# Layer-1 keys and values cut into pieces and moved; expert matrices fetched whole

**Profiler page.** How to read it: one execution, slowest core, us unless ns; L and a number is a source line. 1 busy time by engine, 2 the same in 40 slices (tenths; PEclk the granted TensorE clock), 3 DMA queues, 4 the chain that set the end, 5 groups by cost and what they waited for, 6 DMA issues and landing times.

```text
span 1740.6 us, 17899 instructions
## 1 busy us (share of the span) xinstructions
PE 1582.1 (91%) x7312; PEld 926.1 (53%) x7312; DVE 686.8 (39%) x1065; ACT 341.1 (20%) x530; POOL 88.2 (5%) x118
## 2 busy tenths in 40 slices
PE   6999999999999988989869998999599998998994
PEld 5879876864443333333358877867343443333331
DVE  3666344241332322323465267145423332332236
ACT  3233341101111111111121222240011111111110
POOL 3000000110000000000010001001000000000000
PEclk9999999999999999999979999999599999999997
DMA  8324411579999999999832222213699999999993
GB/s 270 127 73 170 145 49 49 203 270 394 420 421 420 420 421 421 420 420 421 351 121 97 97 97 73 97 66 156 246 420 421 420 420 420 420 420 420 421 421 134
DMA packets 95411, 490.48 MB, mean 282 GB/s; under 512 B 10064, under 2 KB 10144, under 8 KB 46176
## 3 DMA queue, kind: packets, MB, share of 16 engines
q1 hardware_dynamic: 86896, 468.74, 66.8%
q0 software_dynamic: 8432, 20.55, 3.5%
HBM read 491.35 MB, written 6.29 MB: 286 GB/s over the span
## 4 chain that ended last, share of the span: by engine, by line
PE 60%; SPq 17%; DMA 15%; DVE 4%; issue 2%; ACT 1%; DVEq 0%; POOLq 0%
PE ps L692 29%; SPq L614 17%; DMA ring<-in_w_dram 14%; PE ps L975 12%; PE ps L1004 6%; PE ps L788 2%; PE ps L1021 2%; PE ps L855 2%; PE ps L878 2%; PE ps L797 2%; PE ps L734 1%; PE ps L1022 1%; PE ps L956 1%; DVE xs L1391 1%; PE ps L910 1%
## 5 line engine op out<-in xcount | busy, mean ns | idle before, releaser
L975 PE MATMUL ps<-ring,area_b 128*64 128x512 f32 x1664 | 377.7, 599 | 48.2 <-DMA ring<-in_w_dram 46.7
L975 PEld LDWEIGHTS ps<-ring,area_b 128*64 128x64 f32 x1664 | 117.8, 137 | 290.6 <-issue 229.5
L1670 DVE TENSOR_TENSOR area_a<-area_a,ps 64x512 f32<-64x512 f32 x64 | 69.4, 1084 | 449.0 <-ACT area_a L1244 449.0
L1004 PE MATMUL ps<-ring,area_a 128*64 128x512 f32 x800 | 178.4, 595 | 0.6 <-ACT area_a L1248 0.6
L1371 DVE TENSOR_TENSOR w_lo<-ring,w_hi 128x2048 fp32r<-128x2048 f32 x50 | 112.4, 2287 | 121.2 <-ACT w_hi L1134 120.9
L1690 DVE TENSOR_TENSOR xs<-xs,ps 128x512 f32<-128x512 f32 x240 | 151.1, 682 | 14.1 <-PE ps L1022 12.4
L1244 ACT ACTIVATE area_a<-ps 64x512 f32<-64x512 f32 x64 | 37.9, 592 | 538.1 <-PE ps L975 538.1
L1677 DVE SCALAR_TENSOR_TENSOR y_lo<-ps,gate_of,y_hi 128x512 fp32r<-128x512 f32 x64 | 48.0, 750 | 203.0 <-ACT y_hi L1253 203.0
L1134 ACT ACTIVATE w_hi<-ring 128x2048 fp32r<-128x2048 f32 x50 | 93.0, 1910 | 112.3 <-PE ps L692 105.7
L1004 PEld LDWEIGHTS ps<-ring,area_a 128*64 128x64 f32 x800 | 56.1, 137 | 108.6 <-issue 107.9
L1021 PE MATMUL ps<-y_hi,selector 128*128 128x512 f32 x256 | 110.4, 431 | 2.3 <-DVE xs L1690 2.2
(11 more groups left out here) (211 smaller groups left out, 1676.1 us busy)
## 6 DMA issues: line engine op xcount, KB each, us to landing
ring<-in_w_dram SPq DMA_DIRECT2D x308, 1024.0 KB, 26.1
area_x<-in_w_dram SPq DMA_DIRECT2D x52, 1024.0 KB, 26.3
area_kv<-in_w_dram SPq DMA_DIRECT2D x24, 1024.0 KB, 26.6
ring<-in_w_in_odd_dram SPq DMA_DIRECT2D x6, 2048.0 KB, 8.0
ring<-in_wk_x_dram SPq DMA_DIRECT2D x4, 2048.0 KB, 8.0
ring<-in_wv_x_dram SPq DMA_DIRECT2D x4, 2048.0 KB, 8.0
ring<-in_wq_x_dram SPq DMA_DIRECT2D x4, 2048.0 KB, 7.9
ring<-in_wo_x_dram SPq DMA_DIRECT2D x4, 2048.0 KB, 7.9
```

The lines of the kernel that those rows point to most:

```text
L975: mm = pe.matmul(dst[half * SLOTS:(half + 1) * SLOTS, :], xgt[:, k, b * SLOTS:(b + 1) * SLOTS], w[:, half * 2048 + q * HID:half * 2048 + ( ...
L1004: mm = pe.matmul(dsts[h][b * SLOTS:(b + 1) * SLOTS, :], hidt[b][:, 2 * part + q, :], w[:, at_col:at_col + HALF], start=(part == 0 and q == ...
L1670: dve.tensor_tensor(hid[b].rearrange("s (q p) -> s p q", q=4), silu_sb.rearrange("s (p q) -> s p q", q=4), ps[SLOTS:P, H_BANKS[b], :].rear ...
```

**Old kernel.**

- time, median of 3 runs: 1740.61 us (1738.13 to 1742.69)
- the profiled execution, its own time: 1742.73 us
- span of its profile: 1740.6 us
- TensorE (PE) busy: 1582.1 us, 91%
- VectorE (DVE) / ScalarE (ACT) / GpSimd (POOL) busy: 686.8 / 341.1 / 88.2 us
- mean DMA rate: 282 GB/s, 490.48 MB
- chain that ended last: PE 60%, SyncE's queue 17%, DMA 15%, DVE 4%

**Task.**

```python
def memory_cross_attn(x, mem, wq, wk, wv, wo):
    q = (x @ wq).reshape(B, S, N_XHEADS, XHEAD_DIM)
    k = (mem @ wk).reshape(B, M, N_XHEADS, XHEAD_DIM)   # needs mem only, not x
    v = (mem @ wv).reshape(B, M, N_XHEADS, XHEAD_DIM)   # needs mem only, not x
    ...
def expert_block(args):                                  # for each expert
    xblk, e = args
    hid = jax.nn.silu(xblk @ w1[e]) * (xblk @ w3[e])     # w1, w3: 1024 x 512
    return hid @ w2[e]                                   # w2: 512 x 1024
...
for l in range(DEPTH):
    mix = even_mixer(x, ...) if l % 2 == 0 else odd_mixer(x, ...)
    x = layer_norm(ALPHA * x + mix, ln_g[l, 0], ln_b[l, 0])
    xa = memory_cross_attn(x, mem, wq_x[l], wk_x[l], wv_x[l], wo_x[l])
    x = layer_norm(ALPHA * x + xa, ln_g[l, 1], ln_b[l, 1])
    ff = hierarchical_moe(x, wr_group[l], ..., w1[l], w3[l], w2[l])
    x = layer_norm(ALPHA * x + ff, ln_g[l, 2], ln_b[l, 2])
```

**Change tried.** Tiles of the expert loop become whole matrices, one load of 2 MB each (w1 and w3 of the first expert, w1 and w3 of the second, w2 of the first, w2 of the second). The semaphore for half products goes; a product now waits for both of its matrices and frees both slots when it ends. The layer-1 keys go in four pieces: one before the rank, two between rank and slot table, one behind the slot table. The values' first half is one more tile in the ring, fetched ahead of pair 6's, with its two products before and behind the first hidden product of pair 6. Their second half goes to a fixed slot, fetched behind the last expert matrix, with its two products in the layer norm's stretch before layer 1. VectorE makes the low parts of layer 1's first weight tile behind that layer norm and no more ahead of it. The rest of the diff follows the order of the drains.

```diff
@@ -109,6 +111,8 @@
         stream.append(("area", slot, last))
 
     def moe_tiles(l, p, js):
+        if l == 0 and p == V_PAIR:
+            stream.append(("turn", ("v", 1, 0), ("v", 1, 0, MT - 1)))
         for j in js:
             stream.append(("moe", ("moe", l, p, j), None))
 
@@ -123,7 +127,11 @@
 
         x_jobs(0)
         for p in range(PAIRS):
+            if l == 0 and p == V_PAIR:
+                job_at(BX, "v", 1, 0, 0)
             job_at(BHA, "H", l, p, 0)
+            if l == 0 and p == V_PAIR:
+                job_at(BX, "v", 1, 0, 1)
             if p == 0:
                 job_at(BC0, "gate_table", l)
...
@@ -184,29 +194,28 @@
         area_free(AREA_X, "route", l, TT - 1)
         xt_jobs(3 * l + 2, [2])
         job("route", l, 2)
-        if l == 0:
-            k_tile(1, 0)
         xt_jobs(3 * l + 2, [3])
         job("route", l, 3)
         if l == 0:
-            k_tile(1, 1)
-            moe_tiles(l, 0, (0, 1))
+            for c in range(2):
+                k_tile(1, c)
+            k_job(1, 0, 0)
         job("rank", l)
         if l == 0:
-            v_tile(1, 0)
-            moe_tiles(l, 0, (2, 3))
+            k_job(1, 0, 1)
+            k_job(1, 1, 0)
         job("table", l)
         if l == 0:
-            v_tile(1, 1)
-            moe_tiles(l, 0, (4, 5))
-        else:
-            moe_tiles(l, 0, range(PAIR_TILES))
-        for p in range(1, PAIRS):
+            k_job(1, 1, 1)
+        for p in range(PAIRS):
             moe_tiles(l, p, range(PAIR_TILES))
         moe_jobs(l)
         stream.append(("rest", ("rest", l), None))
         if l + 1 < DEPTH:
-            xt_jobs(3 * l + 3, range(TT))
+            stream.append(("kept", ("v", 1, 1), ("v", 1, 1, MT - 1)))
+            for m in range(MT):
+                job_at((turn[0] + 2 * TT - MT) % BANKS, "v", 1, 1, m)
...
         if kind == "moe":
             l, p, j = name[1:]
-            slot = SLOT_ORDER[l][(PAIR_TILES * p + j) % len(SLOT_ORDER[l])]
+            slot = SLOT_ORDER[l][turns[l] % len(SLOT_ORDER[l])]
+            turns[l] += 1
             free = release[slot]
-            landed[slot] += 32
-            if j % 2 == 0:
-                release[slot] = ("mid", MID_FILLS * (PAIRS * l + p) + j // 2 + 1)
-            else:
-                release[slot] = ("filled", (("H", l, p, 0), ("H", l, p, 1), ("Y", l, p, 1))[j // 2])
+            landed[slot] += 16
+            release[slot] = ("filled", (("H", l, p, 0), ("H", l, p, 1), ("Y", l, p, 1))[j // 2])
+        elif kind in ("turn", "kept"):
+            slot = V_SLOT
+            if kind == "turn":
+                slot = SLOT_ORDER[0][turns[0] % len(SLOT_ORDER[0])]
+                turns[0] += 1
+            free = release[slot]
+            landed[slot] += 16
+            release[slot] = ("filled", last)
...
-            def expert_part(w, l, e, k, part):
-
-                rows_of = w[l, bass.ds(e, 1)].rearrange("o (p k) n -> p (o k n)", k=k)
-                return rows_of[:, part * 2048:(part + 1) * 2048]
-
             def load_moe(l, place_, j, a, b, signal):
 
-                first, second = ((w1, a, 8), (w3, a, 8)), ((w1, b, 8), (w3, b, 8))
-                third = ((w2, a, 4), (w2, b, 4))
-                for n, (w, e, k) in enumerate((first, second, third)[j // 2]):
-                    sp.dma_start(place_[:, n * 2048:(n + 1) * 2048], expert_part(w, l, e, k, j % 2)).then_inc(signal, 16)
+                w, e, k = ((w1, a, 8), (w3, a, 8), (w1, b, 8), (w3, b, 8), (w2, a, 4), (w2, b, 4))[j]
+                sp.dma_start(place_, w[l, bass.ds(e, 1)].rearrange("o (p k) n -> p (o k n)", k=k)).then_inc(signal, 16)
 
...
-                if kind in ("split", "whole"):
+                if kind in ("split", "whole", "turn", "kept"):
                     slot, _, free = tile_slots[name]
                     wait_free(free)
                     sp.dma_start(tile_view(slot, KD), source[name]).then_inc(landed[slot], 16)
...
-            def keys(l, c):
+            def key_piece(l, c, j):
                 w = weights("k", l, c)
-                for j in range(2):
-                    dst, done = begin("k", l, c, j)
-                    for m in range(2):
-                        n = 2 * j + m
-                        for k in range(KD):
-                            mm = pe.matmul(dst[:, m * MEM:(m + 1) * MEM], w[:, k, n * P:(n + 1) * P], memt[:, k, :],
-                                           start=(k == 0), stop=(k == KD - 1))
-                    mm.then_inc(done, 1)
-
-            def values(l, c):
+                dst, done = begin("k", l, c, j)
+                for m in range(2):
+                    n = 2 * j + m
+                    for k in range(KD):
+                        mm = pe.matmul(dst[:, m * MEM:(m + 1) * MEM], w[:, k, n * P:(n + 1) * P], memt[:, k, :],
+                                       start=(k == 0), stop=(k == KD - 1))
+                mm.then_inc(done, 1)
+
+            def value_piece(l, c, m):
                 w = weights("v", l, c)
-                for m in range(MT):
-                    dst, done = begin("v", l, c, m)
-                    for k in range(KD):
-                        mm = pe.matmul(dst, memt[:, k, m * P:(m + 1) * P], w[:, k, :], start=(k == 0), stop=(k == KD - 1))
-                    mm.then_inc(done, 1)
+                dst, done = begin("v", l, c, m)
+                for k in range(KD):
+                    mm = pe.matmul(dst, memt[:, k, m * P:(m + 1) * P], w[:, k, :], start=(k == 0), stop=(k == KD - 1))
+                mm.then_inc(done, 1)
...
                 dst = take(at_, "H", p, b)
-                for part in range(2):
-                    w = tile_of(2 * b + part)
-                    for q in range(4):
-                        k = 4 * part + q
-                        for half in range(2):
-                            mm = pe.matmul(dst[half * SLOTS:(half + 1) * SLOTS, :], xgt[:, k, b * SLOTS:(b + 1) * SLOTS],
-                                           w[:, half * 2048 + q * HID:half * 2048 + (q + 1) * HID],
-                                           start=(k == 0), stop=(k == KD - 1))
-                    if part == 0 and not at_.ahead:
-                        mm.then_inc(mid_filled, 1)
+                w = [tile_of(2 * b + half) for half in range(2)]
+                for k in range(KD):
+                    for half in range(2):
+                        mm = pe.matmul(dst[half * SLOTS:(half + 1) * SLOTS, :], xgt[:, k, b * SLOTS:(b + 1) * SLOTS],
+                                       w[half][:, k * HID:(k + 1) * HID], start=(k == 0), stop=(k == KD - 1))
                 mm.then_inc(*at_.fills("H", p, b))
...
-                dsts = [take(at_, "Y", p, h) for h in range(2)]
-                for part in range(2):
-                    w = tile_of(4 + part)
-                    for h in range(2):
-                        for q in range(2):
-                            for b in range(2):
-                                at_col = b * 2048 + q * D + h * HALF
-                                mm = pe.matmul(dsts[h][b * SLOTS:(b + 1) * SLOTS, :], hidt[b][:, 2 * part + q, :],
-                                               w[:, at_col:at_col + HALF],
-                                               start=(part == 0 and q == 0), stop=(part == 1 and q == 1))
-                        if part:
-                            mm.then_inc(*at_.fills("Y", p, h))
-                    if part == 0 and not at_.ahead:
-                        mm.then_inc(mid_filled, 1)
+                w = [tile_of(4 + b) for b in range(2)]
+                for h in range(2):
+                    dst = take(at_, "Y", p, h)
+                    for q in range(4):
+                        for b in range(2):
+                            mm = pe.matmul(dst[b * SLOTS:(b + 1) * SLOTS, :], hidt[b][:, q, :],
+                                           w[b][:, q * D + h * HALF:q * D + (h + 1) * HALF], start=(q == 0), stop=(q == 3))
+                    mm.then_inc(*at_.fills("Y", p, h))
 
             def back_to_tokens(at_, p, ns):
 
@@ -1027,7 +1020,11 @@
                 gathered_rows(at_, 0, 1)
                 for p in range(PAIRS):
                     tile_of = lambda j: main_tile(at_, p, j)
+                    if l == 0 and p == V_PAIR:
+                        value_piece(1, 0, 0)
                     hidden(at_, p, 0, tile_of)
+                    if l == 0 and p == V_PAIR:
+                        value_piece(1, 0, 1)
                     if p == 0:
...
                 transpose_x(3 * l + 2, [2])
                 route(l, 2)
-                if l == 0:
-                    keys(1, 0)
                 transpose_x(3 * l + 2, [3])
                 route(l, 3)
                 if l == 0:
-                    keys(1, 1)
+                    key_piece(1, 0, 0)
                 rank(l)
                 if l == 0:
-                    values(1, 0)
+                    key_piece(1, 0, 1)
+                    key_piece(1, 1, 0)
```

(93 more changed lines are left out.)

**Forecast.** The weight stream was taken to bound both expert loops (DMA at 1.01 of capacity, 420 GB/s). Gains of 13 + 2 - 3.5, about 11 us, plus 2 us for rate, led to 1727 us, range 1709 to 1741.

**Effect.** The edit hardly moved the run time (+0.46%).

The changed kernel takes 1749.93 us in the median (1744.76 to 1751.29), the kernel before 1741.35 us (1737.75 to 1743.26) beside it, seven runs each. The ratio is 1.0046, with a 95% interval of 1.0036 to 1.0056: 8.6 us more, where 1727 us was forecast.

A forecast was written before the change was run, and what follows sets the result against it.

The forecast's parts named there:

- hidden in the layer norm's wait: Before layer 1: the second value half lies in the layer norm's wait behind VectorE, whose work only changes order.
- the wait for gathered rows from layer 1, 5.65 us: Before the expert loop: key pieces of about 7 us cover layer 1's waits; some 2 us for x's last rows return.
- 26 us earlier: Start of the layer-0 expert loop: with the values moved away, the first expert product starts about 26 us earlier.
- The rival, whole matrices in the ring: Expert loops: the seven-slot ring runs dry by 1 us in each of 32 pairs, about 1761 us; chance of slower 0.08.
- The two value products in the middle of the loop (pair 6): Layer-0 loop, pair 6: 14 us of value products fit into TensorE's slack, 3 us per pair and five slots of lead.
- forecast: 13: Layer-0 loop: net 13 us gained, from an earlier gapless stream less one value matrix and a longer last product.
- the 2 for the rate: Weight stream: rows of 16 KB instead of 8 KB may raise the rate slightly; 2 us gain added.
- forecast: 2: Behind the layer-0 loop, in the layer norm's wait: a warmer TensorE may save 2 us.
- a loss of 3.5 us in layer 1: Layer 1: nothing is removed and the stream resumes half a product later, 3.5 us lost.

**Why the prediction was wrong.**

The forecast was 1727 us; the change made the kernel 8.6 us slower, 1749.9 us. **The main cause is two waits that the forecast counted as covered, one in front of the layer-0 expert loop and one behind it, 13.6 and 12.0 us.** They are alike in size. With both taken away and nothing else changed, the kernel took 1725.03 us, 24.9 us less and 16.2 us under the kernel before. With only one of them taken away it was already 3.4 to 5 us faster than the kernel before.

**The wait behind the loop: a PSUM bank, 12.0 us.** The forecast had the second half of the values hidden in the layer norm's wait, "behind VectorE, whose work only changes order". That step failed. The second of the two products writes the bank that the transpose of the first rows of x has just filled. VectorE reads that bank for the low parts of x only after the whole layer norm and the 4.49 us of low weight parts, which the change has put behind the norm. TensorE waits 8.64 us, and three transposes whose rows had been ready from 872.4, 876.7 and 879.4 us on stand behind it until 893.01 us. With another bank for that product, and nothing else changed, the kernel took 1737.9 us instead of 1749.9, and layer 1's first product started at 885.95 instead of 896.85 us. The Trainium skill, in "TensorE: Matmul & The Clock Gate", Part 3 on what overlaps, says that matrix products keep strict order; the transposes held behind a waiting product agree.

**The wait in front of the loop: the gather of rows, 13.6 us.** The forecast took the wait for gathered rows from layer 1, 5.65 us, and had a key piece of 7 us cover it, so that the first expert product would start 26 us earlier. That step failed too: it started 14.7 us earlier. In layer 0 GpSimd issues seven small loads for the next layer's router between the slot table and the gather, which takes 5.85 us; layer 1 has none. In the kernel before, 14 us of value products stood behind the table and hid this. In the changed kernel the rows came 9.15 us after the key piece; the first gather landed only 9.3 us after its issue, with a 2 MB weight load issued 0.19 us behind it. TensorE, idle for 9.15 us, went on at the lower of its two clock levels (1.2 of 2.4 GHz: 0.50 was granted from 376 to 385 us), so that the first product took 9.89 instead of 7.09 us. With the loads moved behind the first two gathers the kernel took 1736.4 us and the first product started at 370.30 us, 24.4 us earlier than in the kernel before and close to the 26 forecast; the tail kept its wait, 7.84 us. What the order of issue, the load beside the gather and the clock each cost is not separated. No wait of TensorE in the kernel before showed this delay, but GpSimd's queue did: seven loads from 379.27 us on, the gather at 385.13 us.

**The rival, whole matrices in the ring.** The forecast named as its strongest danger a ring run dry by slots freed in twos, with 1761 us. It did not happen: whole matrices alone, put into the kernel before, took 1743.1 us, 1.8 us more than the kernel before. With half tiles put back and all the moves kept, the kernel took 1745.6 us, so the moves alone were slower, by 4.3 us.

**What held.** What is gained at the start of the stream-bound loop comes out at its end: with the router loads moved, the first two slots came free 12.6 us earlier than in the changed kernel and the last expert product ended 11.2 us earlier. The two value products in the middle of the loop (pair 6) fitted in: they run at 548 and 563 us, 7.13 us each, and the DMA engines stayed at 1.01 of their capacity from 440 to 680 us.

**How near the terms came.** The kernel without the two waits lands 2 us from the forecast, and that is in part luck, as misses of its terms offset each other. In its profile against that of the kernel before, the first expert product started 22.5 us earlier and not 26, yet the layer-0 loop ended 14.4 us earlier (forecast: 13, and part of the 2 for the rate); the higher rate can have made up for the later start. The stretch from there to the second product of layer 1 was 1.3 us shorter (forecast: 2). The rest lost 0.4 us, where the forecast had a loss of 3.5 us in layer 1. From the first expert product of layer 1 to the end the kernel before took 490.0 us. The changed kernel took 493.6 us, a loss of 3.6 us as forecast, and whole matrices alone lost 4.6 us, but the same loop in the three kernels with one or both waits taken away lost only 0.5 to 1.2 us. From 1375 to 1475 us the granted clock was 0.98 in the first two and 1.00 in these three; that this makes the difference is not shown.

**What was small and off.** The forecast gave 2 us to the larger loads. The rate rose from 420 to 427 GB/s, 1.7%, which on two loops of about 460 us would be worth some 15 us as an estimate. Against it stand two delays in each loop. In layer 1 the first weight load into a slot that the loop frees was issued 5.6 us after the first expert product began in the kernel before and 9.2 us after it in the changed kernel, 3.6 us later. And a product of about 7 instead of 3.6 us follows the last load. Over both loops that is some 14 us, also an estimate, so the two nearly cancel; measured were 1.8 us of loss. In "SBUF — State Buffer", on the knee of the set-up cost, the Trainium skill advises to join transfers into the largest that one can; the rate here agrees, the time of the kernel does not follow from it.

**What to carry to other kernels.**

When work is laid into a wait, its output buffer must be free at that place too: list what still has to be read from the bank and how late in the reader's order it comes, above all where a bank number is worked out from a counter that moves on between two uses. When filler is taken from a stretch, ask of every engine what it does there, not only of the one that waited: here a queue order that cost nothing under 14 us of filler became the critical path under 7 us of it, and the idle stretch that followed cost clock as well. A layer without filler is a good measure of the waits only if the same instructions stand in it.

**What the runs showed beyond that.**

A gather with a 2 MB load issued 0.19 us behind it landed after 9.3 us. With the router loads moved, the first two gathers, 5.4 and 4.0 us ahead of that load, landed after 3.4 to 3.6 us, and the third, 3.1 us behind it, after 7.6 us. In the changed kernel's profile the granted clock also fell in a stretch that the change does not touch: 0.95 and 0.97 from 1013 to 1053 us, 1.00 over the same work before. This was worth 1.6 us: SyncE's load of layer 1's first query matrix is issued 2.9 us later than before (1012.51 against 1009.64 us), that of the first output matrix 4.5 us later (1070.87 against 1066.38 us). What made the clock fall there is not settled. It is not the wait in the tail alone: with half tiles put back, and with the router loads moved, the tail waited 7.62 and 7.84 us and the clock in that stretch was 1.00.
